# The last weight chunk but one in two halves, and GpSimd on one half of the last layer norm

## The chip, the cores and the metric

The kernel runs on the 8 cores of one Trainium2 chip. Each core computes 64 of the 512 tokens on its own, with nothing exchanged between the cores. The time of a run is the device time, in microseconds, of the slowest of the 8 cores, and lower is better.

The engines are named as in the profile: PE is TensorE, PEld its weight load, DVE is VectorE, ACT is ScalarE, POOL is GpSimd, SP is SyncE, which issues the DMAs here (SPq is its queue).

## The reference

One decoder layer in float32, with a residual factor `ALPHA = 2 ** 0.25` and a layer norm behind each of its two parts. The mixer is multi-head latent attention over 16 heads; the second part is a dense MLP with a squared ReLU. The change touches the end of the second part alone.

```python
h = layer_norm(ALPHA * h + mla_mixer(h, ...), ln_g[0, 0], ln_b[0, 0])
h = layer_norm(ALPHA * h + sq_relu_mlp(h, w1, w2), ln_g[0, 1], ln_b[0, 1])

def layer_norm(x, g, b):
    mu = mean(x); var = mean(square(x - mu))
    return (x - mu) * rsqrt(var + 1e-5) * g + b

def sq_relu_mlp(x, w1, w2):              # 2048 -> 8192 -> 2048
    return square(relu(x @ w1)) @ w2
```

## The kernel before

**Weights in chunks.** All weights of a core come from memory as chunks of 128 partitions x 2048 float32 columns (1 MB each), in one fixed order through one queue, SP's. SP waits until the buffer that a chunk goes to is free (`lo_made` of the chunk that had it before) and issues the DMA. A chunk is two units of 1024 columns. Each unit is split into a high and a low part for the matmuls: ACT rounds it (`ACT.Copy` into float32r, L389, counted by `hi_made`), DVE subtracts that from the float32 original (L723, counted by `lo_made`), and PE multiplies by both parts (L1068 and L1069, four matmuls of 512 columns for a unit), counting `used`. The parts lie in four buffers, `parts`.

**The last stage.** `w_down` is the second matrix of the MLP: 64 chunks in four quarters of 512 output columns. The last chunk but one, number `N_CHUNKS - 2`, goes to one of the spare buffers in one DMA of 1 MB; ACT waits for the whole of it before its first unit. The last chunk of all, `N_CHUNKS - 1`, goes to `raw` in three DMAs: half 0 (`load_half`, L335), then two quarters (L355), and its last unit is split in two pieces of 512 columns (L607 on ACT, L1037 on DVE).

**The end of the kernel.** The rows of a core are laid out as 128 partitions x 2 halves x 512 columns in `z`. When the last quarter is multiplied, ACT shifts the half of the sum that lies in the other partitions (`shift_quarter`, L616), DVE adds it (`add_quarter`, L956), takes the statistics (L958), copies and aggregates them (L961, L970), and `scale_rows` makes mean and variance. `variance` (L726) counts `var_made`, ACT takes the root (`root_rows`, L625), and DVE turns it into the inverse root by four small instructions (`inv_root_one`, L732 to L735). The row of the output is (z - mean) * g * inverse root + b, which DVE makes in two instructions for each half:

```python
dve.scalar_tensor_tensor(out=z_low[:, half, :], in0=z[:, half, :], scalar=moments[:, 0:1], in1=ln2_bc[:, 0, half, :],
                         op0=ALU.subtract, op1=ALU.mult)      # gain_half, L965: counts out_gained
dve.scalar_tensor_tensor(out=z[:, half, :], in0=z_low[:, half, :], scalar=ln_stat[4], in1=ln2_bc[:, 1, half, :],
                         op0=ALU.mult, op1=ALU.add)           # L1044: counts out_made
```

The first of them for half 0 stands between L726 and L732, where DVE waits for ACT's root. The order behind the inverse root is L1044 for half 0, L965 for half 1, L1044 for half 1. SP stores each half (L368, 256 KB) as soon as `out_made` counts it, and the program ends when both are stored. POOL does two fills at the start of the program and nothing else.

Of the kernel before, what the change touches and what calls it, by code (L numbers as in the profile page):

```python
# [55 lines left out]
N_CHUNKS = C_DOWN + N_DOWN  # L56
# [19 lines left out]
def chunk_of(u):  # L76

    if u < 2 * C_UV:
        kind, i = EARLY[u]
        return EARLY_CHUNKS.index((kind, i // 2)), i % 2  # L80
    return u // 2, u % 2


def end_of(n):

    if n < C_UV:
        kind, j = EARLY_CHUNKS[n]
        return max(UNIT_OF[kind, 2 * j], UNIT_OF[kind, 2 * j + 1]) + 1
    return 2 * n + 2
# [14 lines left out]
def mla_mlp_program(nc, w_x, w_kv, w_q, w_uq, w_uk, w_uv, w_o, w_up, w_down, table_in, ln2_rows, out):  # L104
    f32, f32r = mybir.dt.float32, mybir.dt.float32r
    ALU, ACT, AX = mybir.AluOpType, mybir.ActivationFunctionType, mybir.AxisListType
    KB = 1024

    with ExitStack() as ctx:
# [4 lines left out]
        def at(name, offset, shape, dt=f32):  # L114
            size = 4
            for n in shape[1:]:
                size *= n
            assert offset + size <= ARENA, name
            return nc.alloc_sbuf_tensor_at(name, shape, dt, offset=base + offset)
# [10 lines left out]
        def sem(name):  # L130
            return ctx.enter_context(nc.semaphore(name))
# [44 lines left out]
        z_low = at("z_low", area_k, [P, 2, COLS])  # L176
        z = at("z", area_k + 4 * KB, [P, 2, COLS])
# [8 lines left out]
        ln2_bc = at("ln2_bc", area_k + 8 * KB, [P, 2, 2, COLS])  # L186
# [11 lines left out]
        moments, nmr = small[:, 30:32], small[:, 32:33]  # L198
# [6 lines left out]
        bank = ctx.enter_context(nc.psum_tensor("bank", [P, 8, COLS], f32))  # L205


        last_loaded = [sem(f"last_loaded{piece}") for piece in range(2)]
        half_loaded = [[sem(f"half_loaded{n}{half}") for half in range(2)] for n in range(2)]
        hi_made, lo_made, used = sem("hi_made"), sem("lo_made"), sem("used")  # L210

# [2 lines left out]
        ln2_spread, ln2_kept = sem("ln2_spread"), sem("ln2_kept")  # L214
# [5 lines left out]
        var_made, root_made, scale_made = sem("var_made"), sem("root_made"), sem("scale_made")  # L220
# [22 lines left out]

        up_kept, up_folded, relu_made = sem("up_kept"), sem("up_folded"), sem("relu_made")
        hid_made, hid_hi, hid_lo = sem("hid_made"), sem("hid_hi"), sem("hid_lo")
        out_gained, out_made, stored = sem("out_gained"), sem("out_made"), sem("stored")

# [23 lines left out]
        def raw_of(n):  # L273
            b = places[n][0]
            return raw[:, b, :] if b < SLOTS else spare_raw[b - SLOTS][:, :]

        def landed(n):

            b = places[n][0]
            return raw_loaded[b], sum(16 for m in ORDER[2:ORDER.index(n) + 1] if places[m][0] == b)  # L280
# [29 lines left out]
        def columns_of(u):  # L310

            n, half = chunk_of(u)
            landed_cols = raw_of(n)[:, UNIT * half:UNIT * half + UNIT]
            for i, tile in enumerate((w_kr, own)):
                if u == UNIT_OF["x", i]:
                    return landed_cols.rearrange("p (k n) -> p k n", k=KD), tile[:, :, 0, :], tile[:, :, 1, :]
            return landed_cols, hi(u), lo(u)
# [6 lines left out]
        @block.sync  # L324
        def _(sp):
            def source(n):
                for first, weights in ((C_DOWN, w_down), (C_UP, w_up), (C_WO, w_o), (C_UV, w_uv)):
                    if n >= first:
                        return weights[n - first]
                kind, j = EARLY_CHUNKS[n]  # L330
                return {"x": w_x, "kv": w_kv, "q": w_q, "uq": w_uq, "uk": w_uk}[kind][j]

            def load_half(n, half, signal):
                cols = slice(UNIT * half, UNIT * half + UNIT)
                sp.dma_start(raw_of(n)[:, cols], source(n)[:, cols]).then_inc(signal, 16)  # L335

            for n in range(2):
                for half in range(2):
                    load_half(n, half, half_loaded[n][half])
            for n in ORDER[2:]:  # L340
                b, before = places[n]
                if before is not None:

                    sp.wait_ge(lo_made, end_of(before))
                elif b >= SLOTS:

                    sp.wait_ge(*spares[b - SLOTS][1])
                if n < N_CHUNKS - 1:
                    sp.dma_start(raw_of(n), source(n)).then_inc(landed(n)[0], 16)
                else:  # L350

                    load_half(n, 0, landed(n)[0])
                    for piece, signal in enumerate(last_loaded):
                        cols = slice(UNIT + COLS * piece, UNIT + COLS * piece + COLS)
                        sp.dma_start(raw_of(n)[:, cols], source(n)[:, cols]).then_inc(signal, 16)  # L355
                if n == 4:
                    sp.dma_start(table[:, :], table_in).then_inc(table_loaded, 16)
                if n == C_UP + 24:

                    sp.wait_ge(lo_made, 2 * C_UP)  # L360
                    sp.wait_ge(h_lo, 4)
                    sp.dma_start(ln2_in[0:2, :], ln2_rows[0]).then_inc(ln2_loaded, 16)
                    sp.dma_start(ln2_b[0:2, :], ln2_rows[1]).then_inc(ln2_loaded, 16)


            for half in range(2):
                sp.wait_ge(out_made, half + 1)
                sp.dma_start(out[:, COLS * half:COLS * half + COLS], z[:, half, :]).then_inc(stored, 16)  # L368
            sp.wait_ge(stored, 32)

        @block.scalar
        def _(act):
            def split(*units):

                for u in units:
                    n, half = chunk_of(u)
                    if n < 2:
                        act.wait_ge(half_loaded[n][half], 16)
                    else:
                        act.wait_ge(*landed(n))  # L380
                    before = unit_places[u][1]
                    if before is not None:

                        act.wait_ge(used, before + 1)
                    if u == 2 * C_UV + 5:

                        act.wait_ge(lo_made, 2 * C_UV + 4)
                    landed_cols, high, _ = columns_of(u)
                    act.activation(high, landed_cols, ACT.Copy).then_inc(hi_made, 1)  # L389

            split(*range(UNIT_OF["uq", 0]))


            act.wait_ge(used, UNIT_OF["q", 7] + 1)
            act.activation(rows[:, 0, :], bank[:, 7, :], ACT.Copy).then_inc(cq_kept, 1)
            act.wait_ge(table_loaded, 16)
            split(UNIT_OF["uq", 0], UNIT_OF["uq", 1])
            act.wait_ge(cq_folded, 1)
            for k in range(KL):
# [304 lines left out]
        def _(pool):  # L704
            pool.memset(qn[:, :, :, OWN:2 * OWN].bitcast(f32), 0.0).then_inc(qn_cleared, 1)
            pool.memset(ones[:, :], 1.0).then_inc(ones_made, 1)

        @block.vector
        def _(dve):
            links = [0]  # L710

            def link(instruction):

                instruction.then_inc(chain, 1)
                links[0] += 1
                dve.wait_ge(chain, links[0])
# [8 lines left out]
            def variance(stat, value, scale, eps):  # L725
                dve.tensor_scalar(stat[0], value, scale, eps, ALU.mult, ALU.add).then_inc(var_made, 1)  # L726
# [26 lines left out]
            for k in range(KL):  # L753
                dve.scalar_tensor_tensor(out=cq_t[:, k, 1, :], in0=bank[:, 5, OWN * k:OWN * k + OWN], scalar=gain_q[:, k:k + 1],
                                         in1=cq_t[:, k, 0, :].bitcast(f32), op0=ALU.mult, op1=ALU.subtract).then_inc(cq_lo, 1)
# [204 lines left out]
                    dve.wait_ge(z_measured, QUARTERS * (n + 1))  # L960
                    link(dve.tensor_copy(stats[0:OWN, 2:4, :], stats[OWN:P, 0:2, :]))  # L961

            def gain_half(half):

                dve.scalar_tensor_tensor(out=z_low[:, half, :], in0=z[:, half, :], scalar=moments[:, 0:1], in1=ln2_bc[:, 0, half, :],  # L965
                                         op0=ALU.subtract, op1=ALU.mult).then_inc(out_gained, 1)

            def scale_rows(n):
                dve.wait_ge(stats_swapped, n + 1)
                link(dve.bn_aggr(moments, stats[:, :, :].rearrange("p c s -> p (c s)")))  # L970
                variance(ln_stat, moments[:, 1:2], 1.0, LN_EPS)
                if n:
                    gain_half(0)
                inv_root_one(ln_stat, 4 + n)
                dve.wait_ge(scale_made, 4 + n)
                if n:
                    return
                dve.scalar_tensor_tensor(out=nmr, in0=moments[:, 0:1], scalar=-1.0, in1=ln_stat[4], op0=ALU.mult, op1=ALU.mult)\
                   .then_inc(z_scaled, 1)
# [60 lines left out]
            scale_rows(1)  # L1040

            for half in range(2):
                dve.wait_ge(out_gained, half + 1)
                dve.scalar_tensor_tensor(out=z[:, half, :], in0=z_low[:, half, :], scalar=ln_stat[4], in1=ln2_bc[:, 1, half, :],  # L1044
                                         op0=ALU.mult, op1=ALU.add).then_inc(out_made, 1)
                if half == 0:
                    gain_half(1)

        @block.tensor
        def _(pe):  # L1050
# [443 lines left out]
```

## Time and profile before

| what | us |
|---|---|
| median of 3 runs | 579.32 (579.23 to 579.48) |
| the profiled execution, its own time | 576.44 |
| its span, first to last instruction of the slowest core (core 5) | 574.7 |
| spans of the 8 cores | 569.2 to 574.7 |
| PE, DVE, ACT, POOL busy on core 5 | 495.7, 473.4, 420.7, 1.2 |
| DMA: share of the 16 engines' span, memory traffic | 94.1%, 314 GB/s |

A time in the views counts from the first instruction of the core's span. The profiled execution took 1.74 us more than its span, since its time also counts what lies around the instructions. An instruction's row gives its start and its length; DVE's rows overlap by some hundredths, since an instruction may start while the one before it still drains.

### The profile page before, as it was taken

How to read it: one execution, taken by the hardware profiler on the slowest of the kernel's cores; microseconds unless marked ns; L12 is line 12 of the kernel's file. 1: busy time of each engine (PE TensorE's matmuls, PEld its weight loads, DVE VectorE, ACT ScalarE, POOL GpSimd, SP SyncE). 2: the span in 40 equal slices, each digit the busy share in tenths (PEclk: the TensorE clock that was granted, in tenths of full speed). 3: DMA queues.
4: the chain of work that ended last, by engine and by line, in shares of the span. 5: the costliest groups of instructions: out<-in, count | busy, mean ns of one | idle time of the engine just before them, and what ended most of it. 6: DMA issues, size and time to landing. Idle time of an engine off the chain costs nothing.

```text
span 574.7 us, 6153 instructions; the slowest of 8 cores (569.2 to 574.7 us)
## 1 busy us (share of the span) xinstructions
PE 495.7 (86%) x2178; PEld 355.4 (62%) x2178; DVE 473.4 (82%) x542; ACT 420.7 (73%) x541; POOL 1.2 (0%) x6
## 2 busy tenths in 40 slices
PE   5999999999998759999999999889787778778773
PEld 4868887789975546666667675556444544445441
DVE  3578866875799979999999999886777788778776
ACT  3568777844898779899898988777575676657662
POOL 0000000000000000000000000000000000000000
PEclk9999999999999969999999999997999899998998
DMA  8999999758999989999999999999999999999991
GB/s 244 340 339 344 337 339 340 226 171 242 283 302 332 343 294 303 342 342 346 342 347 307 340 348 348 342 346 310 338 346 340 344 349 315 339 346 340 344 310 39
DMA packets 25670, 180.89 MB, mean 315 GB/s; under 512 B 2852, under 2 KB 2852, under 8 KB 4136
## 3 DMA queue, kind: packets, MB, share of 16 engines
q1 hardware_dynamic: 25640, 180.50, 94.1%
q8 instruction: 17, 0.28, 0.2%
q14 instruction: 13, 0.11, 0.1%
HBM read 179.97 MB, written 0.52 MB: 314 GB/s over the span
## 4 chain that ended last, share of the span: by engine, by line
DMA 43%; DVE 34%; PE 14%; ACT 5%; issue 3%; SPq 1%; ACTq 0%
DVE parts L723 27%; DMA raw<-w_down 23%; DMA spare<-w_down 12%; DMA raw<-w_uq 4%; DMA raw<-w_q 4%; PE bank L1084 2%; ACT parts L389 2%; PE bank L1068 2%; PE bank L1057 1%; PE bank L1059 1%; PE bank L1058 1%; PE bank L1069 1%; DVE relu_sq L1011 1%; DVE hid_t L1015 1%; PE bank L1076 1%
## 5 line engine op out<-in xcount | busy, mean ns | idle before, releaser
L723 DVE TENSOR_TENSOR parts<-raw,parts 128x1024 fp32r<-128x1024 f32 x200 | 235.8, 1220 | 44.3 <-ACT parts L389 43.8
L389 ACT ACTIVATE parts<-raw 128x1024 fp32r<-128x1024 f32 x200 | 202.1, 1051 | 55.8 <-DMA raw<-w_down 40.2
L1068 PE MATMUL bank<-parts,hid_t 128*128 128x512 f32 x256 | 116.2, 454 | 39.6 <-DVE parts L723 39.3
L723 DVE TENSOR_TENSOR parts<-spare,parts 128x1024 fp32r<-128x1024 f32 x114 | 133.6, 1217 | 17.0 <-ACT parts L389 17.0
L389 ACT ACTIVATE parts<-spare 128x1024 fp32r<-128x1024 f32 x114 | 114.7, 1050 | 26.8 <-DMA spare<-w_down 19.5
L1068 PE MATMUL bank<-parts,h_t 128*128 128x512 f32 x256 | 111.7, 436 | 10.2 <-DVE parts L723 7.7
L1068 PEld LDWEIGHTS bank<-parts,hid_t 128*128 128x128 f32 x256 | 50.0, 195 | 90.5 <-DVE parts L723 70.9
L1069 PE MATMUL bank<-parts,hid_t 128*128 128x512 f32 x256 | 104.1, 406 | 0.0
L1069 PE MATMUL bank<-parts,h_t 128*128 128x512 f32 x256 | 102.1, 399 | 0.0
L1068 PEld LDWEIGHTS bank<-parts,h_t 128*128 128x128 f32 x256 | 48.8, 191 | 47.5 <-DVE parts L723 24.8
L1069 PEld LDWEIGHTS bank<-parts,hid_t 128*128 128x128 f32 x256 | 50.4, 197 | 7.0
L1069 PEld LDWEIGHTS bank<-parts,h_t 128*128 128x128 f32 x256 | 49.2, 192 | 7.6
L1084 PE MATMUL bank<-early_parts 128*128 128x512 f32 x168 | 42.0, 399 | 0.3 <-DVE early_parts L723 0.3
L723 DVE TENSOR_TENSOR early_parts<-raw,early_parts 128x1024 fp32r<-128x1024 f32 x25 | 29.9, 1222 | 10.9 <-ACT early_parts L389 10.7
L1084 PEld LDWEIGHTS bank<-early_parts 128*128 128x128 f32 x168 | 31.4, 190 | 7.7 <-DVE early_parts L723 0.8
L389 ACT ACTIVATE early_parts<-raw 128x1024 fp32r<-128x1024 f32 x25 | 25.7, 1060 | 12.4 <-DMA raw<-w_kv 6.2
L1068 PE MATMUL bank<-parts,o_t 128*128 128x512 f32 x64 | 27.3, 426 | 4.0 <-DVE parts L723 4.0
L1069 PE MATMUL bank<-parts,o_t 128*128 128x512 f32 x64 | 25.3, 395 | 0.0
L1068 PEld LDWEIGHTS bank<-parts,o_t 128*128 128x128 f32 x64 | 12.0, 188 | 12.2 <-DVE parts L723 9.3
L1377 PEld LDWEIGHTS bank<-table,up_rows 128*128 128x128 f32 x128 | 16.7, 191 | 1.4
L1377 PE MATMUL bank<-table,up_rows 128*128 128x64 f32 x128 | 16.0, 268 | 0.0
L1084 PE MATMUL bank<-parts 128*128 128x512 f32 x24 | 8.5, 521 | 6.9 <-DVE parts L723 6.9
(177 smaller groups left out, 513.3 us busy)
## 6 DMA issues: line engine op xcount, KB each, us to landing
raw<-w_down SPq DMA_DIRECT2D x41, 1024.0 KB, 33.7
raw<-w_up SPq DMA_DIRECT2D x38, 1024.0 KB, 19.7
spare<-w_up SPq DMA_DIRECT2D x26, 1024.0 KB, 18.6
spare<-w_down SPq DMA_DIRECT2D x22, 1024.0 KB, 33.4
raw<-w_o SPq DMA_DIRECT2D x8, 1024.0 KB, 16.6
spare<-w_o SPq DMA_DIRECT2D x8, 1024.0 KB, 7.5
raw<-w_kv SPq DMA_DIRECT2D x6, 1024.0 KB, 24.6
raw<-w_uq SPq DMA_DIRECT2D x6, 1024.0 KB, 23.9
```

The costliest lines, as they stand in the source:

```text
L389: act.activation(high, landed_cols, ACT.Copy).then_inc(hi_made, 1)
L723: dve.tensor_tensor(low, landed_cols, high.bitcast(f32), ALU.subtract).then_inc(lo_made, 1)
L1011: dve.tensor_tensor(relu_sq[:, :, :], relu[:, :, :], relu[:, :, :], ALU.mult).then_inc(hid_made, 1)
L1015: dve.tensor_tensor(hid_t[:, 4 * j:4 * j + 4, 1, :], relu_sq[:, :, :], hid_t[:, 4 * j:4 * j + 4, 0, :].bitcast(f32), ALU.subtract)\
L1057: pe.matmul(dst, w_hi, a_hi, start=start, stop=False, skip_group_check=shared)
L1058: pe.matmul(dst, w_hi, a_lo, start=False, stop=False, skip_group_check=shared)
L1059: return pe.matmul(dst, w_lo, a_hi, start=False, stop=stop, skip_group_check=shared)
L1068: pe.matmul(bank[:, b, :], left(x[:, k, :, :]), hi(u)[:, cols], start=start and i == 0, stop=False, skip_group_check=True)
L1069: last = pe.matmul(bank[:, b, :], left(x[:, k, :, :]), lo(u)[:, cols], start=False, stop=stop and i == 1, skip_group_check=True)
L1076: last = pe.matmul(bank[:, 5, OWN * i:OWN * i + OWN], x[:, P * i:P * i + P], fold, start=True, stop=True, skip_group_check=True)
L1084: last = pe.matmul(bank[:, t, :], tokens, weights[:, S:S + LORA], start=k == 0 and m == 0, stop=k == KD - 1 and m == 2, skip_group_check=True)
L1377: last = pe.matmul(bank[:, 2 + j % 2, OWN * i:OWN * i + OWN], up_rows[:, j % 2, P * i:P * i + P], fold, start=True, stop=True)
```

## The change

Two edits. The last chunk but one is loaded in two DMAs of 512 KB, each with a semaphore, and ACT waits for the first alone before it splits unit 0 of that chunk. And the product (z - mean) * g of half 1 is made by POOL, in two instructions (a subtraction of the mean, then a multiplication by g), which wait for `var_made` 5, that is for L726, and for `ln2_kept`. DVE's L965 for half 1 is gone; its last instruction waits for POOL's `second_gained` instead.

```diff
@@ sync engine @@
-                if n < N_CHUNKS - 1:
+                if n < N_CHUNKS - 2:
                     sp.dma_start(raw_of(n), source(n)).then_inc(landed(n)[0], 16)
+                elif n == N_CHUNKS - 2:
+                    load_half(n, 0, near_last_loaded)
+                    load_half(n, 1, landed(n)[0])
                 else:
@@ scalar engine, split @@
                     if n < 2:
                         act.wait_ge(half_loaded[n][half], 16)
+                    elif n == N_CHUNKS - 2 and half == 0:
+                        act.wait_ge(near_last_loaded, 16)
                     else:
                         act.wait_ge(*landed(n))
@@ gpsimd @@
+            pool.wait_ge(ln2_kept, 2)
+            pool.wait_ge(var_made, 5)
+            pool.tensor_scalar(z_low[:, 1, :], z[:, 1, :], moments[:, 0:1], None, ALU.subtract).then_inc(second_centred, 1)
+            pool.wait_ge(second_centred, 1)
+            pool.tensor_tensor(z_low[:, 1, :], z_low[:, 1, :], ln2_bc[:, 0, 1, :], ALU.mult).then_inc(second_gained, 1)
@@ vector @@
             for half in range(2):
-                dve.wait_ge(out_gained, half + 1)
+                dve.wait_ge((out_gained, second_gained)[half], 1)
                 dve.scalar_tensor_tensor(out=z[:, half, :], in0=z_low[:, half, :], scalar=ln_stat[4], in1=ln2_bc[:, 1, half, :],
                                          op0=ALU.mult, op1=ALU.add).then_inc(out_made, 1)
-                if half == 0:
-                    gain_half(1)
```

DVE's last nine rows of the program before, from the variance on. `small` holds the statistics, `ln_bc` the weights g and b spread over the partitions:

```order
L726 TENSOR_SCALAR small<-small 128x1 [waits chain]
L965 SCALAR_TENSOR_TENSOR z_low<-z,small,ln_bc 128x512
L732 RECIPROCAL small<-small 128x1 [waits root_made]
L733 SCALAR_TENSOR_TENSOR small<-small 128x1 [waits chain]
L734 SCALAR_TENSOR_TENSOR small<-small 128x1 [waits chain]
L735 TENSOR_SCALAR small<-small 128x1 [waits chain]
L1044 SCALAR_TENSOR_TENSOR z<-z_low,small,ln_bc 128x512 [waits out_gained,scale_made]
L965 SCALAR_TENSOR_TENSOR z_low<-z,small,ln_bc 128x512
L1044 SCALAR_TENSOR_TENSOR z<-z_low,small,ln_bc 128x512 [waits out_gained]
```

And the same place of DVE in the changed program:

```order
L739 TENSOR_SCALAR small<-small 128x1 [waits chain]
L978 SCALAR_TENSOR_TENSOR z_low<-z,small,ln_bc 128x512
L745 RECIPROCAL small<-small 128x1 [waits root_made]
L746 SCALAR_TENSOR_TENSOR small<-small 128x1 [waits chain]
L747 SCALAR_TENSOR_TENSOR small<-small 128x1 [waits chain]
L748 TENSOR_SCALAR small<-small 128x1 [waits chain]
L1057 SCALAR_TENSOR_TENSOR z<-z_low,small,ln_bc 128x512 [waits out_gained,scale_made]
L1057 SCALAR_TENSOR_TENSOR z<-z_low,small,ln_bc 128x512 [waits second_gained]
```

One instruction of 128x512 has gone from between the last two. The order of the others stands; the last one now waits for POOL.

POOL in the changed program, from the fill of `qn` at the program's start to its end:

```order
L711 MEMSET qn 128x16x64
L712 MEMSET ones 128x1
L717 ISA
L717 TENSOR_SCALAR z_low<-z,small 128x512 [waits var_made,ln2_kept]
L719 TENSOR_TENSOR z_low<-z_low,ln_bc 128x512 [waits second_centred]
```

Before, the two fills were POOL's last. The row ISA is an instruction that the build puts ahead of POOL's first arithmetic; it waits for nothing, so it stands at the program's start.

## Rows read from the trace of the kernel before

**Rows 1.** Spans and granted clocks of the three slowest cores

```profile
core 2: 574.6 us, clock 0.978
...
core 5: 574.7 us, clock 0.974
core 6: 574.6 us, clock 0.982
```

**Rows 2.** The chain that ended last, by engine, share of the span

```profile
DMA 43%; DVE 34%; PE 14%; ACT 5%; issue 3%; SPq 1%; ACTq 0%
```

**Rows 3.** Timeline of core 5, 554 to 565: start, length, engine, line

```profile
554.52 4.80 DVE L723 TENSOR_TENSOR parts<-raw,parts 128x1024 fp32r<-128x1024 f32 x4 [1.09 <-ACT parts L389]
...
555.86 2.01 ACT L389 ACTIVATE parts<-raw 128x1024 fp32r<-128x1024 f32 x2 [0.43 <-DMA raw<-w_down]
...
559.03 2.01 ACT L389 ACTIVATE parts<-spare 128x1024 fp32r<-128x1024 f32 x2 [1.16 <-DMA spare<-w_down]
...
560.12 2.36 DVE L723 TENSOR_TENSOR parts<-spare,parts 128x1024 fp32r<-128x1024 f32 x2 [0.80 <-ACT parts L389]
...
563.54 1.29 DVE L1037 TENSOR_TENSOR parts<-raw,parts 128x512 fp32r<-128x512 f32 x2
...
563.67 0.19 PEld L1068 LDWEIGHTS bank<-parts,hid_t 128*128 128x128 f32 x1 [0.37 <-DVE parts L723]
```

**Rows 4.** SP's queue on core 5: the last weight DMAs' issues

```profile
528.02 5.69 SPq L335 DMA_DIRECT2D raw<-w_down  x1
533.75 5.28 SPq L355 DMA_DIRECT2D raw<-w_down  x2
```

**Rows 5.** DMA issues of core 5, 500 to 576: count, KB each, us to landing

```profile
raw<-w_down SPq DMA_DIRECT2D x1, 512.0 KB, 32.2
raw<-w_down SPq DMA_DIRECT2D x2, 256.0 KB, 26.2
```

**Rows 6.** Timeline of DVE, core 2, 556 to 561

```profile
557.57 2.36 DVE L723 TENSOR_TENSOR parts<-raw,parts 128x1024 fp32r<-128x1024 f32 x2 [0.58 <-ACT parts L389]
560.16 1.23 DVE L723 TENSOR_TENSOR parts<-spare,parts 128x1024 fp32r<-128x1024 f32 x1 [0.22 <-ACT parts L389]
```

**Rows 7.** The same of core 6

```profile
557.57 2.36 DVE L723 TENSOR_TENSOR parts<-raw,parts 128x1024 fp32r<-128x1024 f32 x2 [0.68 <-ACT parts L389]
560.08 1.22 DVE L723 TENSOR_TENSOR parts<-spare,parts 128x1024 fp32r<-128x1024 f32 x1
```

**Rows 8.** Timeline of core 5, all engines, from the variance to the end

```profile
568.42 0.15 DVE L726 TENSOR_SCALAR small<-small 128x1 f32<-128x1 f32 x1
568.50 0.74 DVE L965 SCALAR_TENSOR_TENSOR z_low<-z,small,ln_bc 128x512 f32<-128x512 f32 x1
568.61 0.20 ACT L625 ACTIVATE small<-small 128x1 f32<-128x1 f32 x1 [2.18 <-DVE small L726]
569.15 0.15 DVE L732 RECIPROCAL small<-small 128x1 f32<-128x1 f32 x1
569.34 0.22 DVE L733 SCALAR_TENSOR_TENSOR small<-small 128x1 f32<-128x1 f32 x1
569.60 0.16 DVE L734 SCALAR_TENSOR_TENSOR small<-small 128x1 f32<-128x1 f32 x1
569.79 0.15 DVE L735 TENSOR_SCALAR small<-small 128x1 f32<-128x1 f32 x1
569.98 0.75 DVE L1044 SCALAR_TENSOR_TENSOR z<-z_low,small,ln_bc 128x512 f32<-128x512 f32 x1
570.65 0.75 DVE L965 SCALAR_TENSOR_TENSOR z_low<-z,small,ln_bc 128x512 f32<-128x512 f32 x1
570.76 1.79 SPq L368 DMA_DIRECT2D out_rows<-z  x2
571.43 0.75 DVE L1044 SCALAR_TENSOR_TENSOR z<-z_low,small,ln_bc 128x512 f32<-128x512 f32 x1
```

**Rows 9.** POOL on core 5, the longest of its six instructions

```profile
0.73 0.95 POOL L705 MEMSET qn<- 128x1024 f32 x1 [0.29 <-POOLq L1485]
```

More of the change, by code:

```diff
@@ L205, in mla_mlp_program @@
         bank = ctx.enter_context(nc.psum_tensor("bank", [P, 8, COLS], f32))
-        last_loaded = [sem(f"last_loaded{piece}") for piece in range(2)]
+        last_loaded, near_last_loaded = [sem(f"last_loaded{piece}") for piece in range(2)], sem("near_last_loaded")
         half_loaded = [[sem(f"half_loaded{n}{half}") for half in range(2)] for n in range(2)]
@@ L245, in mla_mlp_program @@
         hid_made, hid_hi, hid_lo = sem("hid_made"), sem("hid_hi"), sem("hid_lo")
-        out_gained, out_made, stored = sem("out_gained"), sem("out_made"), sem("stored")
+        out_gained, second_centred, second_gained = sem("out_gained"), sem("second_centred"), sem("second_gained")
+        out_made, stored = sem("out_made"), sem("stored")
         scored_at, headed_at, projected_at = C_UV, C_WO + 1, C_UP + 1
@@ L961, in add_quarter, with gain_first @@
                     link(dve.tensor_copy(stats[0:OWN, 2:4, :], stats[OWN:P, 0:2, :]))
-            def gain_half(half):
-                dve.scalar_tensor_tensor(out=z_low[:, half, :], in0=z[:, half, :], scalar=moments[:, 0:1], in1=ln2_bc[:, 0, half, :],
+            def gain_first():
+                dve.scalar_tensor_tensor(out=z_low[:, 0, :], in0=z[:, 0, :], scalar=moments[:, 0:1], in1=ln2_bc[:, 0, 0, :],
                                          op0=ALU.subtract, op1=ALU.mult).then_inc(out_gained, 1)
@@ L972, in scale_rows @@
                 if n:
-                    gain_half(0)
+                    gain_first()
                 inv_root_one(ln_stat, 4 + n)
```

## The prediction

> **What bounds the kernel now.** I read the cores' spans first. Three cores end within 0.1 us of each other, 2, 5 and 6 [rows 1], so an edit counts only by what it gives the one of them that it helps least. Then the chain that ended last: DMA holds 43% of it and DVE 34% [rows 2]. Over most of the program the weights set the pace; the change touches neither their bytes nor their order, so up to the last chunk but one nothing moves. What is left is the last 16 us, and there I read the timeline, in two stretches.
>
> The first stretch is the last two chunks on core 5 [rows 3]. ACT is done with the chunk before at 557.87 (555.86 + 2.01) and idles 1.16 us until the whole last chunk but one has landed, at 559.03. DVE is done with its four units at 559.32 and starts on the new chunk at 560.12. From there DVE runs without a gap to its last piece, 560.12 to 564.83, and PE follows it: the last wait of PE for DVE ends at 563.67. So the end of the matmuls is that start of DVE plus a fixed chain.
>
> The second stretch is the tail from the variance on [rows 8]. DVE is the path nearly throughout: the variance is made at 568.57, L965 for half 0 fills DVE to 569.24, four small instructions follow from 569.15, then L1044, L965 and L1044 start at 569.98, 570.65 and 571.43, and SP's second store follows the last. ACT's root is made at 568.81, before DVE is free for it. POOL is idle; its longest instruction of the whole execution is a fill of 1024 columns, 0.95 us [rows 9].
>
> **The load in two halves.** The same bytes go through the same queue; one more DMA is issued. When does half 0 land? The last chunk shows it: its half is issued at 528.02 and lands 32.2 us later, at 560.2 [rows 4, 5], which is 1.2 us behind the landing at 559.03. So I take half 0 of the chunk before to land 1.2 us ahead of the whole, at 557.8. ACT is free at 557.87, has the high part 1.05 us later at about 558.9, and DVE can start when its own last unit lets it. Successive units of DVE start 1.14 apart and last 1.22 (two of them take 2.36 [rows 3]), so the next can start 0.08 before the last one ends, at 559.24. That is 0.88 us sooner on core 5. Unit 1 of the chunk has landed at 559.03 and has its high part at 560.1, before DVE wants it at 560.38; the next unit landed at 560.2, has it by 561.3 and is wanted at 561.5. Nothing else becomes late, so core 5 keeps the 0.88.
>
> The other two cores keep less. On core 2 DVE ended its units at 559.93 and started on the chunk at 560.16 [rows 6]: by the same overlap of 0.08 it gains 0.31. On core 6 it ended at 559.93 and started at 560.08 [rows 7]: 0.23. The new ends are 573.8, 574.3 and 574.4, so **the slowest core gains 0.3 us** (574.7 to 574.4), with the bounds 0 (a core where DVE never waited there) and 0.9 (a run whose slowest core looks like core 5).
>
> The extra issue costs nothing as long as the queue is ahead: the last two pieces take 5.28 us to issue and land 26.2 us after it [rows 4, 5]. One more issue, even of 5.69 us, leaves 20 us of cover; without the cover it would be the whole 5.69. The smaller packets cost nothing I can see: the last 1 MB, in pieces of half a chunk and less, is issued at 533.75 and about 536.4 and lands 26.2 behind that on average, near 561.3, which is 2.3 us after the chunk before it.
>
> **The work taken from DVE.** L965 for half 1 holds DVE from 570.65 to 571.43, when the last L1044 starts [rows 8]. If POOL is done in time, that L1044 starts at 570.65 and the end is **0.78 us sooner**; SP's second store moves along, since SP is free again 0.35 us after it issued the first at 570.76. POOL may start when the variance is made. ACT starts its root 0.04 us after the same event, so POOL can be asked at about 568.6, and it has until 570.65: 2.0 us for two instructions and a hand-over.
>
> How long do they take? The trace has no arithmetic on POOL. The nearest row is the fill: 0.95 us for 1024 columns written, so 0.47 for one pass over 512 [rows 9]. The subtraction reads once and writes once: between one pass, 0.47, and two, 0.95; I take the middle, 0.7. The multiplication reads two operands and writes one: from one pass, 0.47, to three, 1.42; two reads in turn beside an overlapped write would be 0.95, and I take 1.1. Together 0.9 to 2.4, and by my values 1.8 + 0.1 of hand-over: 568.65 to 570.55, just in time. The Trainium skill (GPSIMD Engine Reference, Performance versus the Vector engine) gives about 2.6 cycles an element at 1.2 GHz for two inputs, an estimate of 1.1 us here; no row here shows it.
>
> **What the two engines do to each other.** This decides the sign, and the trace of before has no stretch with both at work, so I bound it. At one end they don't touch each other, and the tail gains 0.78. At the other an instruction of POOL and one of DVE that reads two operands from SBUF exclude each other for their whole length, whichever came first. Which instructions would that be? L965 and L1044 read two tiles; so do L733 and L734, small as they are (128x1), and those stand in the path. The step by step [rows 8, 9]: L965 for half 0 starts at 568.50, before POOL can, so POOL's subtraction waits to 569.24 and holds to 569.94. L733, wanted at 569.34, waits for it and runs to 570.16. POOL's multiplication, asked at about 570.0, takes its turn behind L733 and holds to 571.26. L734, wanted at 570.2, starts only then; L735 follows 0.19 later and L1044 for half 0 another 0.19 later, at 571.64 instead of 569.98. The second L1044 starts 0.67 behind, at 572.31 instead of 571.43: **0.88 us later**. With POOL's short passes (0.47 each) this is 569.71, 570.40, 570.78, 571.45: no loss and no gain. With the long ones (0.95 and 1.42) it is 570.19, 571.83, 572.21, 572.88: 1.45 later. The wait is in a bad place: behind L733 and L734 stand the inverse root, both last products and both stores.
>
> The Trainium skill (SBUF — State Buffer, SBUF: two separate sides) says that VectorE and GpSimd share one pair of ports, held as an exclusive lock for a whole instruction by whichever starts first, and names DVE instructions with two SBUF inputs against GpSimd ones that read SBUF. By that rule the tail is slower than before, by the plain reading of rows it is 0.78 faster; no row here shows which.
>
> I choose the exclusion. DVE and POOL would be reading the same tile `z` and the same `ln_bc` in the same microsecond, and the forecast is the case that I hold a little likelier than the other, not one that a row proves.
>
> **The sum** against the profiled execution's own time: 576.44 - 0.3 (halves) + 0.88 (tail) = 577.0, plus 0.6. The runs' median is 579.32, 2.9 us above the profiled execution; the difference carries over, and the forecast is **579.9 us**.
>
> **The rivals.**
> - *No exclusion, POOL in time.* For it: by my values POOL ends at 570.55, ahead of 570.65, and none of DVE's or ACT's rows in the tail shows one engine slowing another. Against it: it leaves 0.1 us of slack. Time: 579.32 - 0.3 - 0.78 = 578.2; with core 5's 0.88 for the halves, 577.7.
> - *No exclusion, POOL slow.* With the long passes POOL ends at 568.65 + 0.95 + 0.1 + 1.42 = 571.12, and the last L1044 starts at 571.15 instead of 571.43: a gain of 0.28. Time: 578.7.
> - *Exclusion with long passes, the case on the slower side.* One mechanism, at L733 and L734. By the steps above the tail loses what POOL's two instructions take together, less 0.92; so the kernel is slower than before from 1.22 on, and slower by 1.16 from 2.1 on where the halves give nothing. At 2.37, where the slowest core's DVE has no idle time to give to the halves, the time is 579.32 + 1.45 = 580.8, 0.25% slower.
> - *POOL's code comes late.* The ISA row stands at the program's start, 566 us ahead of use, so a load of code should be long done; if instead it is fetched at the first use, each microsecond beyond the 0.1 of slack is lost in full. One round trip of memory like the stores' (the second one issued by 572.55, the span's end at 574.7 [rows 1, 8]) is 2.1 us: 579.32 - 0.3 + 2.0 = 581.0.
> - *The halves change nothing*, because both land together: the forecast becomes 580.2.
>
> **How the numbers follow.** A measurement of this kernel tells about 0.2%, 1.16 us, from no change. Exclusion with middling passes 0.46; exclusion with long passes 0.13; no exclusion and in time 0.24; no exclusion and slow 0.11; late code 0.04; the rest 0.02. The range goes from 578.1 (no exclusion, in time, with a little more from the halves) to 580.9 (exclusion, long passes); outside lie about 0.07 below and 0.08 above. Every case but the extremes is within 1.16 us. Faster by more takes the in-time case and over 0.38 from the halves: a good half of 0.24, so 0.15. Slower takes the long passes without the halves' gain, or late code: 0.14. The rest, 0.71, is no change.
>
> **What would show it.** Halves: on core 5-like cores ACT starts the last chunk but one right behind the chunk before, DVE has no gap between L736 units, and the stretch from that landing to the last matmul is shorter. Tail: under exclusion the reciprocal stands where it did, but a gap of 0.4 us or more opens ahead of L746 or L747, and POOL's two rows fit into those gaps; the first L1057 starts more than 2.5 us after the variance, where it was 1.4. Without it, L745 to L748 keep their spacing (0.19, 0.26, 0.19) and the last L1057 starts 0.67 behind the first, or at POOL's end. The prediction is wrong if POOL runs beside L978 from the start, if either POOL instruction is longer than 1.5 us, or if another core becomes the slowest for reasons ahead of 550 us.

## The result and the profile after

The changed kernel is slower: 581.21 us (median of 6 runs, 580.6 to 582.39) against 579.16 us for the kernel before (6 runs). The ratio is 1.0035, 95% interval 1.0021 to 1.0049, so 1.2 to 2.8 us more. The forecast was 579.9 us with a range of 578.1 to 580.9 and no change as the likeliest; the time lies above the range, and the change is clear of noise. In some executions the cores of one die run at a lower granted clock and the time is 9 us or more longer; the ratios compare the other executions alone.

Nothing of the two profiled executions may be subtracted as a whole. The one of before took 576.44 us, 2.7 us under its kernel's median, the one after 581.11, near its own; of the 4.67 us between them 3.1 lie ahead of the landing of the last weights, in a stage that neither edit touches. So I compare stretches that start at the same event. The tail of the changed kernel on its slowest core, DVE, ACT, POOL and SP in order of time (start, length, engine, line; to be held against [rows 8]):

```profile
571.25 0.15 DVE L739 TENSOR_SCALAR small<-small 128x1 f32<-128x1 f32 x1
571.32 0.74 DVE L978 SCALAR_TENSOR_TENSOR z_low<-z,small,ln_bc 128x512 f32<-128x512 f32 x1
571.43 0.20 ACT L631 ACTIVATE small<-small 128x1 f32<-128x1 f32 x1 [2.18 <-DVE small L739]
571.59 1.91 POOL L717 TENSOR_SCALAR z_low<-z,small 128x512 f32<-128x512 f32 x1 [569.88 <-DVE small L739]
571.97 0.16 DVE L745 RECIPROCAL small<-small 128x1 f32<-128x1 f32 x1
572.17 0.46 DVE L746 SCALAR_TENSOR_TENSOR small<-small 128x1 f32<-128x1 f32 x1
572.66 0.16 DVE L747 SCALAR_TENSOR_TENSOR small<-small 128x1 f32<-128x1 f32 x1
572.85 0.15 DVE L748 TENSOR_SCALAR small<-small 128x1 f32<-128x1 f32 x1
573.04 0.75 DVE L1057 SCALAR_TENSOR_TENSOR z<-z_low,small,ln_bc 128x512 f32<-128x512 f32 x1
573.58 1.33 POOL L719 TENSOR_TENSOR z_low<-z_low,ln_bc 128x512 f32<-128x512 f32 x1
573.82 2.25 SPq L372 DMA_DIRECT2D out_rows<-z  x2
574.95 0.75 DVE L1057 SCALAR_TENSOR_TENSOR z<-z_low,small,ln_bc 128x512 f32<-128x512 f32 x1 [1.15 <-POOL z_low L719]
```

From the start of the variance to the start of the last output it is now 3.70 us (571.25 to 574.95), where it was 3.01 (568.42 to 571.43): **0.69 us lost**. POOL's subtraction took 1.91 us, and DVE sat idle 1.15 us until POOL's product was made. L746 takes 0.46 instead of 0.22; L747 and both L1057 keep their lengths. All 8 cores show 3.70.

From the last output's start to the end of the span it is 579.3 - 574.95 = 4.35 us, where it was 574.7 - 571.43 = 3.27: **another 1.1 us lost**, behind the last instruction of any compute engine. (With the spans to the hundredth it is 4.36 and 3.23; the expectations below carry the difference as 1.08.) Two views say where. First the store DMAs' time from issue to landing; the row of the changed kernel (two stores, so the shortest and the longest are the two, and the median is their mean):

```profile
L372 SPq DMA_DIRECT2D out_rows<-z x2: 343/345/347, 573.8 to 575.7; - x2
...
DMA to landing us min/median/max: 2.0/2.6/3.2
```

and of the kernel before:

```profile
L368 SPq DMA_DIRECT2D out_rows<-z x2: 344/346/348, 570.8 to 572.2; - x2
...
DMA to landing us min/median/max: 2.0/2.2/2.3
```

The 2.3 of before is the first store's; its second store, issued at 572.21, landed at 574.26, 2.05 us later. In the changed kernel the second lands 3.2 us after its issue, and the first takes 2.0. In the trace 15 of the second store's 16 landing signals are in by 577.74, and the last comes at 578.91. The DMA view of a fifth of a microsecond ahead of that shows what else moves then. Changed kernel, 577.5 to 577.7:

```profile
## 3 DMA queue, kind: packets, MB, share of 16 engines
q14 instruction: 1, 0.01, 9.7%
```

The same row of the kernel before stands at 571.2 to 571.4:

```profile
q14 instruction: 1, 0.01, 9.6%
```

It is one packet of 8 KB of program code. Before, it starts at 571.27, 0.16 us ahead of the last output, behind the first store's issue (570.76) and ahead of that store's first packet of data (571.56); the first store landed at 573.05, 1.2 us ahead of the second. Now it starts at 577.56, 2.6 us behind the last output and inside the second store, on all 8 cores alike (2.57 to 2.62), and ends at 577.87. What moves next, 577.8 to 577.9, is one small packet of the store:

```profile
DMA packets 1, 0.00 MB, mean 0 GB/s; under 512 B 1, under 2 KB 1, under 8 KB 1
```

It is the last of the store's 16 packets of 4 bytes, at 577.87; the other 15 are done by 577.39. So it goes 0.5 us late, right behind the code. Its landing signal comes 1.03 us behind it, where the second store of before has 0.34: these 0.7 us no row explains. That the packet of code is the cause of all of it rests on the experiments below that move it.

The halves did what they were to do. ACT on the same core, and DVE (to be held against [rows 3]):

```profile
559.58 2.01 ACT L395 ACTIVATE parts<-raw 128x1024 fp32r<-128x1024 f32 x2 [0.67 <-DMA raw<-w_down]
561.50 1.99 ACT L395 ACTIVATE parts<-spare 128x1024 fp32r<-128x1024 f32 x2
```

```profile
560.68 2.36 DVE L736 TENSOR_TENSOR parts<-raw,parts 128x1024 fp32r<-128x1024 f32 x2 [0.33 <-ACT parts L395]
562.95 2.35 DVE L736 TENSOR_TENSOR parts<-spare,parts 128x1024 fp32r<-128x1024 f32 x2
565.22 1.22 DVE L736 TENSOR_TENSOR parts<-raw,parts 128x1024 fp32r<-128x1024 f32 x1
```

ACT goes from the chunk before into the last but one without a wait, and DVE has no gap. In all, from the last weights' landing to the end of the span it is 14.6 to 14.7 us on the five slowest cores, where it was 13.1 on the three slowest of before: 1.5 to 1.6 us more, of the 2.05 that the times show.

### The profile page after: what moved, and what is told of

Read it like the earlier page. It is cut to its first block, busy times and chain, and to the rows that moved or that the text cites. A ratio compares the mean times of both kernels' runs of the same rounds, so it can differ in the third digit from the quotient of the medians.

```text
span 579.3 us, 6158 instructions; the slowest of 8 cores (573.1 to 579.3 us)
## 1 busy us (share of the span) xinstructions
PE 494.3 (85%) x2178; PEld 353.7 (61%) x2178; DVE 472.7 (82%) x541; ACT 420.4 (73%) x541; POOL 4.4 (1%) x8
## 4 chain that ended last, share of the span: by engine, by line
DMA 40%; DVE 31%; PE 18%; ACT 5%; issue 3%; SPq 1%; POOL 0%; POOLq 0%; ACTq 0%
DMA raw<-w_down 35%; DVE parts L736 26%; DMA raw<-w_kv 5%; PE bank L1095 4%; ACT parts L395 2%; PE bank L1079 2%; PE bank L1080 2%; PE bank L1068 1%; PE bank L1070 1%; PE bank L1069 1%; PE bank L1087 1%; SPq L350 1%; PE bank L1103 1%; DVE relu_sq L1024 1%; DVE hid_t L1028 1%
```

## The experiments

Three questions came of this: which edit costs what, why POOL's subtraction is so long, and what moves the packet of code. A run with no ratio below was executed once, with the profile. "Tail" is the stretch from the variance's start to the last output's (3.01 before, 3.70 changed), "end stretch" the one from there to the span's end (3.2 to 3.3 and 4.3 to 4.4; one core of before has 3.4).

**The halves alone.** The diff of the load and of ACT's wait, nothing else.

> The load in halves alone; POOL does nothing at the end, DVE's program is that of before, SP issues one DMA more. The changed kernel lost 2.05 us against before, and its profile shows where on a core: 0.69 between the variance and the last product, 1.08 between the last product's start and the end of the span. Theory A (both losses come with the GpSimd edit): this kernel keeps 3.01 us from the variance to the last product and about 3.2 from there to the end, and its time is 0 to 0.5 us below before, 578.7 to 579.2. Rival B (the last 1.08 us comes from SP's program, which is one DMA longer): the stretch behind the last product is 4.3 us here too, and the time is 0.5 to 1.1 above before. Rival C (the smaller packets slow the loads): the last landings come later and the time is above before without either stretch being longer.

Ratio to before 0.9996 (0.9977 to 1.0015). Tail 3.01, end stretch 3.19 to 3.43. From the last weights' landing to the end of the span the slowest cores of before have 13.1 us and those of this kernel 12.8 to 12.9: the halves give about 0.25 us, seen in profiles, too little for the timing. It lies ahead of the variance: from the landing to the variance's start the slowest cores of before have 6.9 us, core 5 among them, and the five slowest here 6.4 to 6.6. A holds for this edit; SP's additional DMA doesn't make the late end (B falls), and there is no sign of C.

**The GpSimd edit alone.** The diff of POOL and DVE, the last chunk but one in one DMA.

> The GpSimd edit alone; the last chunk but one comes in one DMA as before. Theory A: both stretches are those of the changed kernel (3.70 and 4.3 us), and the time is 1.8 us above before plus what the halves gave, 580.9 to 581.5. Rival B (SP's longer program makes the late end): the second stretch is 3.2 us and the time is 0.7 us above before, 579.9.

Ratio 1.0055 (1.0028 to 1.0081), so 1.6 to 4.7 us more; A's 1.8 is inside, near the lower end. Tail 3.70, end stretch 4.3 to 4.4 on all cores. Both losses are this edit's.

**One instruction more on DVE.**

```diff
             links = [0]
+            dve.memset(small[:, 70:71], 0.0)
```

> The changed kernel with one small fill (128x1) more at the start of DVE's program, which waits for nothing; it puts back the count of DVE's instructions, which the change had lowered by one. In the changed kernel one packet of 8 KB of instructions (queue 14) falls into the second store, and 15 of the 16 engines' signals of that store land 1.2 us ahead of the last; in the kernel before that packet comes ahead of both stores. Theory D (it is DVE's program that fetches its last block there, and the place hangs on the count of its instructions): the packet is ahead of the second store's packets again, the stretch behind the last product is about 3.2 us instead of 4.3, and the time is 1.1 us below the changed kernel, about 580.1. Rival E (GpSimd's work so near the end, or its own end, brings the packet there): 4.3 us and 581.2 as before.

Tail 3.70, as it was. End stretch 3.2 on all 8 cores. Core 0's stores and last output:

```profile
577.33 2.25 SPq L372 DMA_DIRECT2D out_rows<-z  x2
578.46 0.75 DVE L1058 SCALAR_TENSOR_TENSOR z<-z_low,small,ln_bc 128x512 f32<-128x512 f32 x1 [1.15 <-POOL z_low L719]
```

```profile
DMA to landing us min/median/max: 2.0/2.1/2.1
```

The packet of code starts at 577.5, 0.9 us ahead of the last output instead of 2.6 behind it, and the store lands in 2.1 us. A fill of 128x1 at the start of the program took 1.1 us off its end. The ratio to before is 1.0016 (0.9995 to 1.0036).

**What one instruction of POOL takes.** Three pairs of the same forms at the start of the program (with DVE's fill). The diff leaves out a fill of `ckv_n` ahead of them.

```diff
+            for k in range(3):
+                pool.tensor_scalar(ckv_n[:, 0, :], ckv_n[:, 1, :], ones[:, 0:1], None, ALU.subtract).then_inc(probed, 1)
+                pool.wait_ge(probed, 2 * k + 2)
+                pool.tensor_tensor(ckv_n[:, 0, :], ckv_n[:, 0, :], ckv_n[:, 1, :], ALU.mult).then_inc(probed, 1)
+                pool.wait_ge(probed, 2 * k + 3)
```

> The changed kernel with DVE's additional fill, and at the start of POOL's program, while DVE has nothing to do (its first instruction starts at 5 us), three pairs of the same two forms on 128x512 float32 in SBUF: a subtraction with a pointer scalar and a product of two tiles. In the changed kernel's tail the subtraction took 1.91 us and the product 1.33. Theory F (the first use of a form is dear): the first subtraction here takes much longer than the second and third, and the one in the tail becomes shorter than 1.91. Theory G (the form is that slow by itself): all three take about 1.9 here, and 1.9 in the tail. Theory H (DVE's work beside it slows it): all take 0.5 to 1.4 here, and 1.9 still in the tail.

Core 1, POOL and DVE; DVE's first large instruction is the one at 6.84:

```profile
1.90 1.57 POOL L717 TENSOR_SCALAR ckv_n<-ckv_n,ones 128x512 f32<-128x512 f32 x1 [0.19 <-POOL ones L713]
3.55 1.26 POOL L719 TENSOR_TENSOR ckv_n<-ckv_n 128x512 f32<-128x512 f32 x1
4.91 1.56 POOL L717 TENSOR_SCALAR ckv_n<-ckv_n,ones 128x512 f32<-128x512 f32 x1
6.55 1.26 POOL L719 TENSOR_TENSOR ckv_n<-ckv_n 128x512 f32<-128x512 f32 x1
6.84 2.06 DVE L746 TENSOR_TENSOR parts<-raw,parts 128x1024 fp32r<-128x1024 f32 x1 [5.99 <-ACT parts L396]
7.91 3.47 POOL L717 TENSOR_SCALAR ckv_n<-ckv_n,ones 128x512 f32<-128x512 f32 x1
8.82 1.21 DVE L746 TENSOR_TENSOR early_parts<-raw,early_parts 128x1024 fp32r<-128x1024 f32 x1
```

Alone, the subtraction takes 1.57 us the first time and 1.56 the second: no price of a first use (F falls), and 1.6 rather than 1.9 by itself (G falls as stated, though most of the length is the form's own). The product takes 1.26. H's 0.5 to 1.4 is missed too, by the 1.57; the subtraction in this core's tail takes 1.92, as H has it. Beside DVE's work each engine stretches the other: DVE's subtraction of two tiles, asked at 6.84 while POOL's product runs to 7.81, takes 2.06 instead of 1.22; POOL's next, asked at 7.91, takes 3.47, and ends 1.35 behind the end of DVE's second instruction (10.03). The other way round, on core 6 DVE starts at 6.43, 0.12 us ahead of POOL's product: DVE keeps its 1.23, and the product takes 2.24.

**DVE's large instruction out of POOL's way.** The changed kernel with DVE's product for half 0 behind the inverse root.

```diff
-                if n:
-                    gain_first()
                 inv_root_one(ln_stat, 4 + n)
+                if n:
+                    gain_first()
```

> The changed kernel with DVE's own product for half 0 moved from between the variance and the reciprocal to behind the inverse root, so that no large instruction of DVE stands beside the start of POOL's subtraction. In the changed kernel that subtraction took 1.91 us; alone, at the start of the probe, 1.57; and where a large DVE subtraction of two tiles ran beside it 2.41 or 3.47. Theory K (POOL's read waits until DVE's instruction with two tiles is over, and from then takes 1.44 to its end): the subtraction takes 1.57 here, DVE's second small instruction of the inverse root 0.22 instead of 0.46 or blocked by less, and POOL's product, which reads two tiles, meets DVE's product or first output and one of them is stretched by up to 1 us. Rival L (1.91 is what the form takes late in the program): 1.9 here too.

Core 0, DVE and then POOL:

```profile
569.85 0.42 DVE L746 SCALAR_TENSOR_TENSOR small<-small 128x1 f32<-128x1 f32 x1
...
570.57 0.74 DVE L978 SCALAR_TENSOR_TENSOR z_low<-z,small,ln_bc 128x512 f32<-128x512 f32 x1
571.43 1.60 DVE L1057 SCALAR_TENSOR_TENSOR z<-z_low,small,ln_bc 128x512 f32<-128x512 f32 x1
```

```profile
569.57 1.57 POOL L717 TENSOR_SCALAR z_low<-z,small 128x512 f32<-128x512 f32 x1 [567.87 <-DVE small L739]
571.22 1.26 POOL L719 TENSOR_TENSOR z_low<-z_low,ln_bc 128x512 f32<-128x512 f32 x1
```

K holds for the subtraction: it is back at 1.57, so in the changed kernel 0.35 of its 1.91 were a wait for L978. For L746 K had 0.22, or at least a shorter wait than in the changed kernel's 0.46; it is 0.42, hardly shorter. The product in turn holds DVE's first output, 1.60 instead of 0.75: it ended at 573.03, 0.55 behind POOL's end. And the subtraction holds DVE only at its beginning. L746, asked 0.28 us after POOL's start, is 0.20 longer than alone, but L978, which reads two tiles, runs its usual 0.74 from 570.57 while the subtraction goes on to 571.14. The same in the changed kernel: L1057 at 573.04 runs beside the subtraction's last 0.46 us unhindered. So exclusion is real, and how long an instruction of POOL excludes DVE differs by its form: about the first 0.5 us of 1.57 for one input tile; for two tiles about 1.1 of 1.26 (DVE's 1.60 is 0.85 more than its 0.75, and it was asked 0.21 behind the product's start).

The kernel gains nothing by it: tail 3.72 to 3.73 on all cores, where the changed kernel has 3.70, since the wait moved from POOL's subtraction to DVE's first output. End stretch 4.1 to 4.2.

**The packet of code without any GpSimd.** The kernel before with one instruction less on DVE, at about 60 us.

```diff
-            for twin in range(2):
-                dve.reduce_sum(cq_sum[:, twin, :], cq_sq[...], AX.X).then_inc(cq_summed, 1)
+            dve.reduce_sum(cq_sum[:, :, :], cq_sq[...].unsqueeze(1).broadcast_to([P, 2, OWN, KL]), AX.X).then_inc(cq_summed, 2)
```

> The kernel before, with no work for GpSimd at the end, and DVE's program one instruction shorter at about 60 us: two equal sums (128x64 each) made by one instruction. The tail's instructions and their order are untouched. In the kernel with DVE's fill added, the late packet of instructions came 3.5 us earlier and the stretch from the last product's start to the end went from 4.3 to 3.2 us on every core. Theory D (the place of the last fetch hangs on the count of DVE's instructions alone): one fewer moves it into the second store here as well; the packet starts about 2.6 us behind the last product's start instead of 0.2 to 0.45 ahead of it, and the stretch is 4.3 instead of 3.2. Rival E (it takes GpSimd's late work too): 3.2.

Tail 3.01, untouched; end stretch 4.2 to 4.3 on all 8 cores; the packet 2.5 us behind the last output. Core 0's store row and last two of DVE:

```profile
DMA to landing us min/median/max: 2.0/2.6/3.1
```

```profile
571.51 0.75 DVE L964 SCALAR_TENSOR_TENSOR z_low<-z,small,ln_bc 128x512 f32<-128x512 f32 x1
572.29 0.75 DVE L1043 SCALAR_TENSOR_TENSOR z<-z_low,small,ln_bc 128x512 f32<-128x512 f32 x1
```

The span ends at 576.6, 4.3 behind 572.29; the second store took 3.0 to 3.1 us to land on all cores. This is the changed kernel's late end with no late work of GpSimd in it; E falls, D stands.

**The control.** The changed kernel with one small copy more on ACT.

```diff
             act.wait_ge(table_loaded, 16)
+            act.activation(small[:, 70:71], table[:, 0:1], ACT.Copy)
```

> The changed kernel with one small copy (128x1) more in ScalarE's program at about 30 us; DVE's count is that of the changed kernel. The control for the fill on DVE. Theory D: nothing moves, 4.3 us from the last product's start to the end. Rival: if any added instruction of either engine that shares the fetching queue moves the packet, 3.2 us.

End stretch 4.2 to 4.3, the packet 2.5 behind the last output: nothing moved. It is DVE's count that moves the packet, as far as one instruction more on ACT can tell.

**The times once more, on one chip.**

> The changed kernel itself once more, on the same chip as the next two, for the comparison of their times. Theory D with the halves' 0.25: 0.69 + 1.08 - 0.25 = 1.5 us above before, a ratio of 1.0026. Rival (more than these three terms is lost): 2 us or more above, as the first 6 runs had it.

> The changed kernel with the one fill more on DVE, timed a second time. Theory D: 1.08 us below the changed kernel and 0.4 above before, a ratio to before of 1.0008. Rival: equal to the changed kernel.

| kernel | ratio to before | interval | tail | end stretch |
|---|---|---|---|---|
| changed, again | 1.0036 | 1.0014 to 1.0057 | 3.70 | 4.2 to 4.4 |
| changed, one more on DVE | 0.9992 | 0.9969 to 1.0015 | 3.70 | 3.2 to 3.3 |

The changed kernel is slower by as much as in the first measurement. With one fill on DVE the kernel can't be told from before. D's 1.0026 and 1.0008 lie inside the intervals. The two ratios are 2.6 us apart where the end stretch gives 1.1; the intervals are too wide to say whether more than the stretch is in it.

**A version without GpSimd.** The halves, and DVE's product for half 1 ahead of the inverse root.

```diff
                 if n:
                     gain_half(0)
+                    gain_half(1)
@@
-                if half == 0:
-                    gain_half(1)
```

> The halves alone, without GpSimd, and DVE's product for half 1 moved up behind that for half 0, ahead of the inverse root; DVE's count is that of before. It adds 0.67 us ahead of the reciprocal and takes away 0.78 between the two outputs: the last output should start 2.90 us behind the variance, 0.11 sooner than before, and the end comes 0.36 us sooner with the halves, a ratio of 0.9994, which the timing cannot tell from 1. Rival: DVE's small instructions wait longer behind two large ones than behind one, and the last output starts 3.0 or more behind the variance.

Ratio 0.9994 (0.9976 to 1.0013). Tail 2.89, 0.12 less than before; end stretch 3.2 to 3.3; from the last landing to the end 12.7 to 12.8 on the slowest cores, 0.3 to 0.4 less than before's 13.1. By its profile it beats both kernels; by its time it can't be told from before.

**The packet's cost in the time.** The kernel before with one instruction less, timed.

> The kernel before with DVE's program one instruction shorter at about 60 us (two equal sums made by one instruction) and nothing else, now timed. Its one profile had the late packet of instructions in the second store and 4.2 to 4.3 us instead of 3.2 from the last product's start to the end. Theory D: those 1.08 us show in the time as well, a ratio of 1.0019 with nothing of GpSimd in the kernel. Rival M: the changed kernel lost more than its tail shows (2.0 us against 1.5), so the late packet costs more in the time than in the span, and the ratio is 1.003 or above. Rival N: the time does not move, 1.000.

Ratio 1.0009 (0.9994 to 1.0024), end stretch 4.2 to 4.3 again. The interval holds both 1.0019 and 1.000, so between D and N the timing doesn't decide; M's 1.003 lies outside.

## Why the prediction was wrong

- **The halves: right, in mechanism and size.** 0.3 us forecast, about 0.25 seen. The 0.88 that the working had for a core like 5 shows on none of the slowest cores.
- **POOL's subtraction: mis-sized.** I took 0.7 us, the middle of 0.47 and 0.95, from a fill of 1024 columns [rows 9]; it takes 1.57 alone and 1.91 here, outside my own bounds and over the 1.5 that I had named as a sign of being wrong. A fill says nothing of arithmetic on that engine: its 0.95 us for 1024 columns is less than 1.57 for 512. The product was 1.1 against 1.26 alone and 1.33 here.
- **The exclusion: there, but not as I had it.** I let it hold for an instruction's whole length and put it on DVE's path through L733 and L734, so that the first output would start 1.66 us later. L746 is longer by 0.24, L747 by nothing, and the first output starts 1.79 behind the variance's start, where it was 1.56. The path went through POOL instead: the variance, 1.91, 1.33, the last output. Forecast for the tail 0.88, measured 0.69, for another reason than mine: two errors that nearly cancelled. On its main point the Trainium skill (SBUF — State Buffer, SBUF: two separate sides) agrees with the traces: whichever comes first, the other waits, DVE 2.06 us for 1.22 and 1.60 for 0.75, GpSimd 2.24 for 1.26. That a GpSimd instruction holds the ports for its whole length they don't bear out for one input, where DVE's two-tile product ran its usual 0.74 beside it; there the measurement decides. The Trainium skill (GPSIMD Engine Reference, Performance versus the Vector engine) has about 2.6 cycles an element at 1.2 GHz for two inputs, by estimate 1.1 us here; 1.26 was measured.
- **The step that failed: nothing in the sum for the end behind the last output.** I wrote that "SP's second store moves along". It did, and then took 3.2 us to land instead of 2.05, 1.1 us more, because with one instruction less on DVE the last 8 KB of code are fetched inside it. Shown by three kernels beside the changed one: one more on DVE takes it away, one more on ACT doesn't, one less on DVE alone brings it into the kernel before. Why the count of DVE's instructions sets the moment of that fetch, the runs don't show.

The sum with measured terms is 0.69 + 1.1 - 0.25 = 1.5 us, or 580.7, against 2.05 measured with 1.2 to 2.8 as its interval. The remaining half microsecond stays open. It may be noise: the sum lies inside every interval. But the changed kernel timed twice (1.0035 and 1.0036) and the GpSimd edit alone (1.0055) all came out above their sums, while the kernel before with the late packet (1.0009) came out below its own. My case on the slower side had the size nearly right, at 580.8, by a mechanism that did not occur; that is luck. What I had called a rival, POOL slow without exclusion, was the nearest in kind: the last output waited for POOL's product. With 1.57 and 1.26 in place of 0.95 and 1.42 it would have forecast 568.65 + 1.57 + 0.1 + 1.26 = 571.58, plus L978's 0.35, a loss of 0.5 instead of a gain of 0.28.

No run has POOL do both operations in one instruction.

## What to carry to other kernels

Price an instruction on an engine by a row of the same form on that engine; where there is none, let the range be several times the nearest row, not its neighbourhood. Work handed to GpSimd must be short beside the gap that it fills, here 3.2 us in a gap of 2.0. DVE's two-tile instructions beside its own make one of the two wait; moving one of them away only moved the wait here (3.70 and 3.73), so count all that stand in the stretch before moving any. Behind the last compute instruction look at the stores' landing and at what else the DMA engines carry there: if a small edit moves the end by about a microsecond for no reason in its own rows, add or take away one instruction far from it and see whether the end moves.

## What the runs showed of the hardware

- GpSimd, 128x512 float32: a subtraction with a pointer scalar takes 1.57 us alone, longer than a product of two tiles, 1.26; first use and later use are alike (1.57, 1.56). For comparison, a fill of 128x1024 takes 0.95.
- DVE and GpSimd hold each other off: DVE's 1.22 became 2.06 beside GpSimd's product, its 0.75 became 1.60; GpSimd's 1.57 became 1.91 and 3.47 beside DVE. The one-input form held a small instruction of DVE for only some 0.5 us from its start, and DVE's 128x512 product, begun 1.0 us behind that start, ran its usual 0.74.
- A fetch of 8 KB of code in the last store puts its landing from 2.0 to 2.2 us (the kernel before) to 3.1 to 3.2 (the changed one), and where it falls moves with the count of DVE's instructions. It needs only one more or less among the 542 that the profile counts for DVE.
